# A decoder layer: the fourth projection of the delta output's gate, from the feature stage to the front of the fill products

## The chip, the cores and the metric

The kernel runs on one core of a Trainium2 chip. Its engines are TensorE (matrix products, PE in the rows, with PEld for its weight loads), VectorE (DVE), ScalarE (ACT), GpSimd (POOL) and SyncE (SP, which issues most DMAs). Each runs its own instructions in program order, and they wait for each other by semaphores. The metric is the device time of one execution in microseconds (us), the median of several runs. The kernel before takes 2868.61 us, median of 3 runs from 2867.28 to 2873.4.

## The reference

One layer for 2048 tokens of width 1024. The input is normalised and modulated; one combined projection gives the attention's q, k and v, the delta rule's q, k and v, its beta and decay, its output gate `dn_z`, and two branch gates. Branch A is attention in a window of 128 with 8 heads; branch B is a gated delta rule in chunks with a triangular solve. The part that matters here:

```python
aq, ak, av, dn_qkv, dn_b, dn_a, dn_z, gate_a, gate_d = jnp.split(proj, split_idx, axis=-1)
...
o_dn = rms_norm(o_dn, dn_norm_g) * jax.nn.silu(
    dn_z.astype(F32).reshape(B, S, DN_HEADS, DN_VAL_DIM))
...
merged = jax.nn.sigmoid(gate_a) * y_attn + jax.nn.sigmoid(gate_d) * y_dn
return merged @ w_out
```

The merged branches are added to the input, and a SwiGLU layer of hidden width 2816 follows.

## The kernel before

**Blocks and units.** The tokens are worked in four blocks of 512 (`b` = 0 to 3; the text calls them blocks 0 to 3). A block's input projections and output products go by weight units of 128 x 1024. SyncE loads a unit into one of three raw buffers, ScalarE copies it to a rounded high part `w_hi` (L1074, `split`), and VectorE subtracts to get the low part `w_lo` (L1616). TensorE then makes 24 products of 128 x 512 for the unit (L2457, `by_feature`): eight blocks of the depth by three pairs of parts. The product lands in one of four banks, which ScalarE empties.

**Stages of a block.** First come the units of the delta rule's q, k and v with their convolution. Then comes the feature stage: attention's projection, the per-tile work on the delta rule's keys (`turn_features`, `key_grams`, VectorE's `key_products`), and the four projections of `dn_z`, one for each head (`z_unit(0)` to `z_unit(3)`), which ScalarE empties with a Silu into `z_act` (`z_out`, L1286). Then come the mixers: four slots `t` = 0 to 3, one for each tile of 128 tokens.

**The mixers' slots.** In each slot TensorE turns q and k (`turn_attention`, L2494 and L2495), makes the scores of two head groups (`score`, L2699), turns the probabilities (`turn_probs`, L2709) and multiplies by the values (`attend`, L2721). Between these short products stand fill products, so that TensorE has work while the other engines answer: `fill(n)` makes the next n products of the sixteen units of the two branch gates, in their order. After slots 0 and 1 a last `fill` brings the count up to a fixed total, 111 products for each slot.

**What the other engines do there.** VectorE prepares q and k of a tile in five steps (`prepare`, the last rotation is L1893): it sums squares, waits for GpSimd's power, multiplies and rotates. Then come the splits, the maxima of the scores (`max_scores`, L2048 to L2054) and in slots 0 and 1 the elimination that inverts 32 x 32 blocks (`sweep`, L2068 and L2071), 31 sweeps that are spread over the two slots. ScalarE copies the turned q and k (L1344), the scores (L1350), makes the exponentials (L1356) and scales by the reciprocal of their sum (L1364), which GpSimd makes (L979). It needs a table for Exp and another for Silu; where they alternate, a load of the table stands between. When the elimination ends, its result goes by DMA to an image in memory and back as `lc_t` and `lc_u`; slot 2 begins with `turn_attention` and `level_x` (L2741), which needs that image.

**After the mixers** come the branch products, the output product and, after every second block, the SwiGLU layer for two blocks at once. Order is set by the code of each engine; no scheduler moves anything, apart from the table loads, which the compiler puts in.

Of the kernel before, what the change touches and what calls it, by code (L numbers as in the profile page):

```python
# [61 lines left out]
U_Z = U_AT + 2 * (ATW // 256)  # L62
U_GATE = U_Z + 4
# [11 lines left out]
J_Z = J_AT + 2 * 3  # L75
J_GATE = J_Z + 4
# [162 lines left out]
def layer_program(nc, x, cond, pos, ada_w, ada_bc, g1, g2, qkg, sinks, a_log, dt_bias, conv_w,  # L239
# [24 lines left out]
    h_hi, o = at("h_hi", [P, KD, BLK], fp32r, zone1)  # L264
# [89 lines left out]
    for k in range(2):  # L354
        t, q = at(f"br_m{k}", [P, BLK], fp32, q)
# [12 lines left out]
    for k in range(T_RING):  # L368
        for kept, name in ((td_hi, "hi"), (td_lo, "lo")):
            t, o = at(f"td_{name}{k}", [P, BLK], fp32r, o)  # L370
# [5 lines left out]
    for k in range(3):  # L376
        t, o = at(f"sd_tmp{k}", [P, FW], fp32, o)
# [275 lines left out]
    with nc.Block() as block:  # L653
# [396 lines left out]
        def _(act):  # L1050
# [14 lines left out]
            def split(b, u):  # L1065

                s = slot(b, u)
                if b * U_PER + u >= NB * U_PER:
                    return
                act.wait_ge(w_loaded[s], 16 * ((b * U_PER + u) // RING + 1))  # L1070
                unit_used(b, u - RING)
                if b == 2 and u < RING:
                    act.wait_ge(p_used.sem, p_used.at(0, (229, 231, 227)[u]))
                act.activation(w_hi[s][:, :], w_raw[s][:, :], ACT.Copy).then_inc(w_high.sem, 1)  # L1074
# [159 lines left out]
            for b in range(NB):  # L1234
# [48 lines left out]
                def z_out(h):  # L1283

                    act.wait_ge(full.sem, full.at(b, J_Z + h + 1))
                    act.activation(z_act[:, h, :], bank(J_Z + h), ACT.Silu).then_inc(a_evac, 1)  # L1286
# [48 lines left out]
                split(b, U_GATE)  # L1335
                key_decays(3)
                z_out(2)
                split(b, U_GATE + 1)
                z_out(3)

                def keep_qk(t):

# [4 lines left out]
                def own_scores(t, g):  # L1347

                    act.wait_ge(scores.sem, scores.at(b, 2 * t + g + 1))
                    act.activation(by_parity(sc[:, 4 * g:4 * g + 4, 0:P]), halves(0), ACT.Copy).then_inc(own_copied.sem, 1)  # L1350

                def exponentials(t, g):

                    act.wait_ge(maxed.sem, maxed.at(b, 2 * t + g + 1))
                    for h in range(4 * g, 4 * g + 4):
                        last = act.activation(sc[:, h, :], sc[:, h, :], ACT.Exp, bias=a_mx[:, h:h + 1],  # L1356
                                              accum_out=a_sm[:, h:h + 1])
                    last.then_inc(exped.sem, 1)
# [27 lines left out]
                def gate_out(i):  # L1386
                    act.wait_ge(full.sem, full.at(b, J_GATE + i + 1))
                    act.activation(gates[:, i, :], bank(J_GATE + i), ACT.Copy).then_inc(a_evac, 1)
# [24 lines left out]
                    split(b, U_GATE + g + 2)  # L1413

                for t in range(2):
                    g = 4 * t
                    split_gate(g)
                    keep_qk(t)
                    if t == 0:
                        begin_inverse()  # L1420
                    own_scores(t, 0)
                    split_gate(g + 1)
                    exponentials(t, 0)
                    own_scores(t, 1)
                    normalise(t, 0)
                    gate_out(g)
                    squares(t + 1)
                    exponentials(t, 1)
                    normalise(t, 1)
                    split_gate(g + 2)  # L1430
                    gate_out(g + 1)
                    if t == 1:
                        end_inverse()
                    split_gate(g + 3)
                    gate_out(g + 2)
                    attention_out(t)
                    gate_out(g + 3)
                act.wait_ge(at_ssq.sem, at_ssq.at(b, 3))
                squares(3)
                for t in (2, 3):  # L1440
                    g, c = 4 + 2 * t, t - 2
# [134 lines left out]
        def _(dve):  # L1576
# [33 lines left out]
            def split(b, u):  # L1610

                s = slot(b, u)
                if b * U_PER + u >= NB * U_PER:
                    return
                dve.wait_ge(w_high.sem, b * U_PER + (u + 1))
                dve.tensor_tensor(w_lo[s][:, :], w_raw[s][:, :], w_hi[s][:, :].bitcast(fp32), ALU.subtract  # L1616
                                  ).then_inc(w_ready.sem, 1)
# [277 lines left out]
            for b in range(NB):  # L1895
# [53 lines left out]
                for c in range(DNT):  # L1949
# [16 lines left out]
                    for k in range(1, TAPS):  # L1966
                        dve.drain()
                        last = dve.scalar_tensor_tensor(a, qkv[:, c, k:k + BLK], taps[:, c, k:k + 1], a, ALU.mult, ALU.add)
# [60 lines left out]
                        key_norms(t + 1)  # L2029
                for step in range(5):  # L2030
                    prepare(b, 0, step)
                split(b, U_GATE + 1)

                def sink_column():
                    dve.drain()
# [90 lines left out]
                def split_gate(g):  # L2126

                    split(b, U_GATE + g + 2)

                first = 0  # L2130
                for t, (n0, n1, n2) in enumerate(((4, 5, 8), (4, 6, 4))):
                    g = 4 * t
                    if t == 0:
                        split_gate(g)
                    sink_column()
                    max_scores(t, 0)
                    if t:
                        split_gate(g)
                    if t == 0:
                        dve.wait_ge(begun.sem, begun.at(b, 1))  # L2140
                        dve.wait_ge(gathered.sem, gathered.at(b, 16 * NBASE))
                    sweeps(first, n0)
                    if t == 0:
                        split_gate(g + 1)
                    max_scores(t, 1)
                    if t:
                        split_gate(g + 1)
                    prepare(b, t + 1, 0)
                    sweeps(first + n0, n1)
                    if t:  # L2150
                        split_gate(g + 2)
                        sweeps(first + n0 + n1, n2)
                    for half in range(2):
                        split_probs(t, half)
                    if t == 0:
                        split_gate(g + 2)
                    for step in range(1, 5):
                        prepare(b, t + 1, step)
                    split_gate(g + 3)
                    if t == 0:  # L2160
                        sweeps(first + n0 + n1, n2)
                    first += n0 + n1 + n2
                for t in (2, 3):
                    g, c = 4 + 2 * t, t - 2
# [197 lines left out]
        def _(pe):  # L2362
# [82 lines left out]
            def by_feature(b, u, j, hi, lo, kk=range(KD), first=0, count=None):  # L2445


                s, n = slot(b, u), 3 * len(kk)
                count = n if count is None else count
                if first == 0:  # L2450
                    pe.wait_ge(w_ready.sem, w_ready.at(b, u + 1))
                    free_bank(b, j)
                for i in range(first, first + count):
                    k, part = kk[i // 3], i % 3
                    w = (w_lo if part == 2 else w_hi)[s][:, k * P:k * P + P]
                    r = (lo if part == 1 else hi)[:, k, :]
                    last = pe.matmul(bank(j), w, r, start=(i == 0), stop=(i == n - 1))  # L2457
                return last
# [89 lines left out]
            for b in range(NB):  # L2548
# [13 lines left out]
                if b == 0:  # L2562
                    for k in range(KD):
# [9 lines left out]
                        for c in range(2):  # L2573
                            last = by_feature(b, U_DN + c, c, h_hi, h_lo, first=3 * k, count=3)
# [10 lines left out]
                for c in range(2, DNT):  # L2585
                    feature_unit(U_DN + c, j_dn(c), h_hi, h_lo)
                    if c == 2:
                        pe.wait_ge(a_evac, emptied(b, J_BOTH + 2, "A"))
                        pe.sem_inc(alone, 1)
                        for t in range(NT):  # L2590
                            last = pe.matmul(mb[:, t * 8:t * 8 + 8], ba_sb[:, t * P:t * P + P], gather8[:, :], start=True, stop=True)
# [55 lines left out]
                def z_unit(h):  # L2647
                    feature_unit(U_Z + h, J_Z + h, h_hi, h_lo)

                token_half(U_AT, J_AT, 0)  # L2650
                for t in range(NT):
# [10 lines left out]
                        token_half(u + 2, j + 2, 0, (lambda: modulation_product(0)) if t == 0 else None)  # L2662
                    else:
                        z_unit(2 * t - 4)
                z_unit(3)

                left = [0]

                def fill(count):

                    count = min(count, 16 * 24 - left[0])
                    while count:
                        i, at_ = divmod(left[0], 24)
                        n = min(count, 24 - at_)
                        last = by_feature(b, U_GATE + i, J_GATE + i, h_hi, h_lo, first=at_, count=n)
                        if at_ + n == 24:
                            last.then_inc(full.sem, 1)
                        left[0] += n
                        count -= n
# [123 lines left out]
                for t in range(2):  # L2803
                    fill(12 if t == 0 else 6)
                    turn_attention(t)
                    fill(8)
                    score(t, 0)
                    fill(20)
                    score(t, 1)
                    fill(32)  # L2810
                    turn_probs(t)
                    fill(22 if t == 0 else 30)
                    attend(t)
                    fill(111 * (t + 1) - left[0])
                for t in (2, 3):
                    c = t - 2
                    turn_attention(t)
# [44 lines left out]
                turn_delta(2)  # L2862
                fill(12)
                delta_products(3)
                fill(16 * 24)
                turn_delta(3)

                def branch(i, side):
# [152 lines left out]
```

## Time and profile before

| | us |
|---|---|
| median of 3 runs | 2868.61 |
| lowest, highest run | 2867.28, 2873.4 |
| profiled execution, first to last instruction | 2869.9 |
| TensorE busy | 2827.2 |
| VectorE busy | 1815.7 |
| ScalarE busy | 1238.8 |
| GpSimd busy | 133.1 |

The profile is of one execution, and its span of 2869.9 us is the time that the page and the trace give for it. Its mean granted TensorE clock is 0.996 of full speed (2.4 GHz); a few stretches of some us show 0.50. TensorE's busy time counts products whose ends overlap the next start, so of two starts in a row the distance says how long a product holds the engine.

### The profile page before, as it was taken

To read this page: it belongs to the slowest core of one execution; us is meant where nothing else is said; L and a number is where in the kernel's file an instruction comes from. 1 tells how busy PE (TensorE), PEld (TensorE's weight loads), DVE (VectorE), ACT (ScalarE), POOL (GpSimd) and SP (SyncE) were. 2 spreads that over 40 slices of the span, in tenths; PEclk is the share of its full clock that TensorE was granted. 3 is DMA by queue.
4 is the path that set the end of the run, shared out by engine and by line. 5 is a ranking of instruction groups with operands and counts; after the bars stand their busy time and mean duration, and the time that the engine had idled before them with its cause. 6 is when DMAs were issued, how large, how long until landed. Compare 5 with 4: busy or idle time off the path is not lost.

```text
span 2869.9 us, 39887 instructions
## 1 busy us (share of the span) xinstructions
PE 2827.2 (99%) x14954; PEld 2329.4 (81%) x14954; DVE 1815.7 (63%) x3122; ACT 1238.8 (43%) x2232; POOL 133.1 (5%) x124
## 2 busy tenths in 40 slices
PE   9999999999999999999999999999999999999999
PEld 6887888977877888888889878788778888888887
DVE  5876566875687666657976666665757622223686
ACT  4554535554544333344445555355444311112343
POOL 0011000010020000000000110000100100000000
PEclk9999999999999999999999999999999999999999
DMA  7443353533448777785433334424343666677743
GB/s 303 158 140 101 129 177 117 189 101 105 161 165 317 294 290 294 291 341 192 136 119 107 120 99 137 148 89 151 81 141 122 223 239 232 242 246 265 298 135 102
DMA packets 222511, 523.51 MB, mean 182 GB/s; under 512 B 43248, under 2 KB 43504, under 8 KB 213360
## 3 DMA queue, kind: packets, MB, share of 16 engines
q1 hardware_dynamic: 173344, 423.40, 44.2%
q10 hardware_dynamic: 48976, 97.56, 9.0%
q8 instruction: 120, 1.97, 0.3%
q14 instruction: 71, 0.58, 0.1%
HBM read 362.03 MB, written 158.86 MB: 182 GB/s over the span
## 4 chain that ended last, share of the span: by engine, by line
PE 85%; DVE 6%; ACT 3%; DMA 2%; DVEq 2%; issue 1%; SPq 1%; POOL 0%; ACTq 0%
PE gb L2457 26%; PE mb L2501 22%; PE gb L2501 19%; PE gb L2882 5%; PE gb L2487 4%; PE mb L2726 2%; PE mb L2699 1%; PE mb L2721 1%; PE mb L2627 1%; ACT sc L1364 1%; DVE tmp_c L2068 1%; DVE w_lo L1616 1%; DVE inv_c L2071 1%; DMA ada_buf<-in_ada_w 1%; DVE a_mx L2052 1%
## 5 line engine op out<-in xcount | busy, mean ns | idle before, releaser
L2457 PE MATMUL gb<-h_hi,w_hi 128*128 128x512 f32 x1024 | 407.6, 398 | 3.9 <-DVE w_lo L1616 3.4
L2457 PE MATMUL gb<-h_lo,w_hi 128*128 128x512 f32 x1024 | 405.7, 396 | 0.0
L2457 PE MATMUL gb<-h_hi,w_lo 128*128 128x512 f32 x1024 | 405.7, 396 | 0.0
L2501 PE MATMUL mb<-t_hi,fw_both 128*128 128x512 f32 x1056 | 349.7, 393 | 9.6 <-DVE t_lo L1794 5.5
L1616 DVE TENSOR_TENSOR w_lo<-w_raw,w_hi 128x1024 fp32r<-128x1024 f32 x216 | 262.7, 1219 | 79.8 <-ACT w_hi L1074 78.9
L1074 ACT ACTIVATE w_hi<-w_raw 128x1024 fp32r<-128x1024 f32 x216 | 228.0, 1055 | 87.9 <-PE gb L2882 40.7
L2501 PEld LDWEIGHTS mb<-t_hi,fw_both 128*128 128x128 f32 x1056 | 199.9, 189 | 54.9 <-DVE t_lo L1794 8.1
L2457 PEld LDWEIGHTS gb<-h_hi,w_hi 128*128 128x128 f32 x1024 | 192.7, 188 | 52.9 <-issue 7.3
L2457 PEld LDWEIGHTS gb<-h_lo,w_hi 128*128 128x128 f32 x1024 | 192.8, 188 | 42.6 <-issue 4.8
L2457 PEld LDWEIGHTS gb<-h_hi,w_lo 128*128 128x128 f32 x1024 | 192.7, 188 | 39.9
L2501 PE MATMUL gb<-td_hi,fw_both 128*128 128x512 f32 x704 | 219.6, 390 | 0.3 <-DVE td_lo L1783 0.2
L2501 PE MATMUL mb<-t_lo,fw_both 128*128 128x512 f32 x528 | 206.9, 392 | 0.0
L1140 ACT ACTIVATE td_hi<-td_raw 128x512 fp32r<-128x512 f32 x154 | 96.5, 627 | 167.1 <-DMA td_raw<-scratch_hid 64.3
L2501 PE MATMUL mb<-td_hi,fw_both 128*128 128x512 f32 x528 | 163.4, 389 | 0.0
L1148 ACT ACTIVATE snap<-mb 128x512 f32<-128x512 f32 x88 | 52.4, 597 | 250.2 <-PE mb L2501 249.5
L2501 PEld LDWEIGHTS gb<-td_hi,fw_both 128*128 128x128 f32 x704 | 132.2, 188 | 28.8 <-issue 1.6
L1845 DVE TENSOR_TENSOR c_sum<-gb,snap 128x512 f32<-128x512 f32 x88 | 60.3, 687 | 148.7 <-PE gb L2501 148.2
L1783 DVE TENSOR_TENSOR td_lo<-td_raw,td_hi 128x512 fp32r<-128x512 f32 x154 | 105.7, 687 | 70.3 <-ACT td_hi L1140 70.0
L2501 PE MATMUL gb<-td_lo,fw_both 128*128 128x512 f32 x352 | 137.0, 389 | 0.0
L2501 PEld LDWEIGHTS mb<-t_lo,fw_both 128*128 128x128 f32 x528 | 99.9, 189 | 20.5
L2501 PE MATMUL gb<-t_hi,fw_both 128*128 128x512 f32 x352 | 115.4, 389 | 0.9 <-DVE t_lo L1798 0.9
L2501 PE MATMUL mb<-h_hi,fw_both 128*128 128x512 f32 x352 | 116.3, 390 | 0.0
(370 smaller groups left out, 5962.1 us busy)
## 6 DMA issues: line engine op xcount, KB each, us to landing
w_raw<-in_wstream SPq DMA_DIRECT2D x216, 512.0 KB, 3.6
scratch_parts<-fw_both ACTq DMA_DIRECT2D x154, 512.0 KB, 4.0
fw_both<-scratch_parts SPq DMA_DIRECT2D x154, 512.0 KB, 4.6
scratch_hid<-spill SPq DMA_DIRECT2D x22, 1792.0 KB, 7.4
td_raw<-scratch_hid SPq DMA_DIRECT2D x154, 256.0 KB, 2.9
ada_buf<-in_ada_w SPq DMA_DIRECT2D x24, 1024.0 KB, 7.7
w_raw<-in_wgate SPq DMA_DIRECT2D x34, 512.0 KB, 8.1
wq<-in_wdown SPq DMA_DIRECT2D x8, 1280.0 KB, 11.0
```

Of the source, the lines that this page charges most:

```text
L1074: act.activation(w_hi[s][:, :], w_raw[s][:, :], ACT.Copy).then_inc(w_high.sem, 1)
L1140: act.activation(td_hi[step % T_RING][:, :], td_raw[k][:, :], ACT.Copy).then_inc(t_high.sem, 1)
L1148: act.activation(snap[k][i % 2][:, :], bank_of(i, p), ACT.Copy).then_inc(gate_acts.sem, 1)
L1364: last = act.activation(sc[:, h, 0:P], sc[:, h, 0:P], ACT.Copy, scale=a_sm[:, h:h + 1])
L1616: dve.tensor_tensor(w_lo[s][:, :], w_raw[s][:, :], w_hi[s][:, :].bitcast(fp32), ALU.subtract).then_inc(w_ready.sem, 1)
L1783: dve.tensor_tensor(td_lo[k][:, :], td_raw[raw_slot(step)][:, :], td_hi[k][:, :].bitcast(fp32), ALU.subtract).then_inc(t_ready.sem, 1)
L1845: dve.tensor_tensor(c_sum[k][i % 2][:, :], bank_of(i, p), other[i % 2][:, :], ALU.add).then_inc(gate_sums.sem, 1)
L2457: last = pe.matmul(bank(j), w, r, start=(i == 0), stop=(i == n - 1))
L2487: last = pe.matmul(pair(j)[:, t, :], l, w, start=first, stop=final, skip_group_check=True)
L2501: done = pe.matmul(out, w, (lo if part == 1 else hi)[:, tile, :] if tile is not None else (lo if part == 1 else hi), start=(first and part ...
L2726: last = pe.matmul(out[:, h, :], lhs(h), rhs(h), start=True, stop=True)
L2882: last = pe.matmul(bank(j), w, r, start=(k == 0 and part == 0), stop=(k == 3 and part == 2))
```

## The change

The unit of the fourth projection of `dn_z` is no longer multiplied at the end of the feature stage. It becomes the first of the fill units, so there are 17 of them, and the fixed total after slots 0 and 1 goes from 111 to 123 for each slot. The counts of the single `fill` calls stay. ScalarE's Silu of that projection moves behind the first exponentials of slot 0, and the splits of the first four gate units move one place later on ScalarE and VectorE, with one more at the start of slot 1.

```diff
@@ scalar
                 z_out(2)
-                split(b, U_GATE + 1)
-                z_out(3)
...
                 for t in range(2):
-                    g = 4 * t
+                    g = 4 * t - (t == 0)
+                    if t:
+                        split_gate(3)
                     split_gate(g)
...
                     exponentials(t, 0)
+                    if t == 0:
+                        z_out(3)
                     own_scores(t, 1)
                     normalise(t, 0)
-                    gate_out(g)
+                    gate_out(4 * t)
@@ vector
                 for step in range(5):
                     prepare(b, 0, step)
-                split(b, U_GATE + 1)
...
-                    g = 4 * t
-                    if t == 0:
-                        split_gate(g)
+                    g = 4 * t - (t == 0)
+                    split_gate(3 if t else g)
                     sink_column()
                     max_scores(t, 0)
@@ tensor
-                z_unit(3)
...
-                    count = min(count, 16 * 24 - left[0])
+                    count = min(count, 17 * 24 - left[0])
...
-                        last = by_feature(b, U_GATE + i, J_GATE + i, h_hi, h_lo, first=at_, count=n)
+                        last = by_feature(b, U_Z + 3 + i, J_Z + 3 + i, h_hi, h_lo, first=at_, count=n)
...
-                    fill(111 * (t + 1) - left[0])
+                    fill(123 * (t + 1) - left[0])
...
-                fill(16 * 24)
+                fill(17 * 24)
```

On TensorE, around slot 0's `turn_attention` in block 0, the kernel before has this (`w_hi1` and `w_lo1` are the first gate unit's parts, `w_hi0` and `w_lo0` those of the fourth projection's unit):

```order
L2457 MATMUL gb<-h_hi_58,w_lo1_56 128x512
L2494 MATMUL mb<-ident_183,qk_69 128x128 x4
L2495 MATMUL mb<-ident_183,qk_69 128x128
L2457 MATMUL gb<-h_hi_58,w_hi1_53 128x512
L2457 MATMUL gb<-h_lo_59,w_hi1_53 128x512
```

And the changed kernel has this at the same place:

```order
L2457 MATMUL gb<-h_hi_58,w_lo0_55 128x512
L2494 MATMUL mb<-ident_183,qk_69 128x128 x4
L2495 MATMUL mb<-ident_183,qk_69 128x128
L2457 MATMUL gb<-h_hi_58,w_hi0_52 128x512
L2457 MATMUL gb<-h_lo_59,w_hi0_52 128x512
```

The transposes stand 24 products nearer to the feature stage, inside the fourth projection instead of inside the first gate unit.

On ScalarE, from the first scores of slot 0 to its second exponentials (`sc` holds the scores, `a_sm` their sums, `z_act` the Silu of `dn_z`), the kernel before has this:

```order
L1350 ACTIVATE sc_111<-mb 128x2x2x128
L1074 ACTIVATE w_hi1_53<-w_raw1_50 128x1024
L1356 ACT_TABLE_LOAD
L1356 ACTIVATE sc_111,a_sm_242<-sc_111,a_mx_241 128x129 x4
L1350 ACTIVATE sc_111<-mb 128x2x2x128
L1364 ACTIVATE sc_111<-sc_111,a_sm_242 128x128 x4
L1388 ACTIVATE gates_60<-gb 128x512
L1290 ACTIVATE at_sq_104<-proj_68 128x640
```

And the changed kernel, whose line numbers are two lower here:

```order
L1348 ACTIVATE sc_111<-mb 128x2x2x128
L1074 ACTIVATE w_hi0_52<-w_raw0_49 128x1024
L1354 ACT_TABLE_LOAD
L1354 ACTIVATE sc_111,a_sm_242<-sc_111,a_mx_241 128x129 x4
L1286 ACT_TABLE_LOAD
L1286 ACTIVATE z_act_87<-gb 128x512
L1348 ACTIVATE sc_111<-mb 128x2x2x128
L1362 ACTIVATE sc_111<-sc_111,a_sm_242 128x128 x4
L1386 ACTIVATE gates_60<-gb 128x512
L1290 ACTIVATE at_sq_104<-proj_68 128x640
L1354 ACT_TABLE_LOAD
L1354 ACTIVATE sc_111,a_sm_242<-sc_111,a_mx_241 128x129 x4
```

The Silu of the fourth projection has come in between, and with it two table loads: eight more rows on ScalarE in the four blocks. The orders of SyncE and GpSimd are the same in both kernels.

## Rows read from the trace of the kernel before

**Rows 1.** Part 1 of the page: busy us (share of the span) xinstructions.

```profile
PE 2827.2 (99%) x14954; PEld 2329.4 (81%) x14954; DVE 1815.7 (63%) x3122; ACT 1238.8 (43%) x2232; POOL 133.1 (5%) x124
```

**Rows 2.** The waits of TensorE: waited for, us in total, times, longest.

```profile
PE mb L2741 <- DMA lc_u<-scratch_u: 6.0, 4, 1.8
```

**Rows 3.** TensorE's timeline, block 1, ends of slots 1 and 2: start us, us, what.

```profile
633.80 0.39 PE L2457 MATMUL gb<-h_hi,w_lo 128*128 128x512 f32 x1
634.78 0.50 PE L2457 MATMUL gb<-h_hi,w_hi 128*128 128x512 f32 x1 [0.59 <-DVE w_lo L1616]
...
636.71 0.27 PE L2495 MATMUL mb<-ident,qk 128*128 128x128 f32 x1
638.46 0.56 PE L2741 MATMUL mb<-lc_t,lc_nt 32*32 32x32 f32 x16 [1.47 <-DMA lc_u<-scratch_u]
...
663.37 0.27 PE L2495 MATMUL mb<-ident,qk 128*128 128x128 f32 x1
663.58 0.59 PE L2741 MATMUL mb<-lc_t,lc_nt 32*32 32x32 f32 x16
```

**Rows 4.** TensorE's timeline, starts of slot 0, block 1 and then block 2.

```profile
560.76 0.48 PE L2457 MATMUL gb<-h_hi,w_hi 128*128 128x512 f32 x1
...
574.48 0.60 PE L2494 MATMUL mb<-ident,qk 128*128 128x128 f32 x4
...
1607.34 0.60 PE L2494 MATMUL mb<-ident,qk 128*128 128x128 f32 x4
```

**Rows 5.** VectorE's timeline, slot 0 of block 1, then of block 2.

```profile
568.47 0.82 DVE L1874 TENSOR_TENSOR qk<-proj,a_rs 128x640 f32<-128x640 f32 x1 [2.07 <-POOL a_rs L955]
...
571.13 0.23 DVE L1893 TENSOR_TENSOR qk<-rot_c,rot_s 128x80 f32<-128x80 f32 x1
...
586.37 0.17 DVE L2054 TENSOR_SCALAR a_mx<-a_mx 128x4 f32<-128x4 f32 x1
...
1604.81 0.23 DVE L1893 TENSOR_TENSOR qk<-rot_c,rot_s 128x80 f32<-128x80 f32 x1
```

**Rows 6.** ScalarE's timeline, slot 0 of block 1.

```profile
571.95 0.60 ACT L1286 ACTIVATE z_act<-gb 128x512 f32<-128x512 f32 x1 [3.89 <-PE gb L2457]
...
579.36 1.06 ACT L1074 ACTIVATE w_hi<-w_raw 128x1024 fp32r<-128x1024 f32 x1 [0.57 <-PE gb L2457]
580.44 1.28 ACT L1356 ACT_TABLE_LOAD   x1
...
583.20 0.19 ACT L1356 ACTIVATION_READ_ACCUMULATOR sc<-sc,a_mx 128x1 f32 x1
584.03 0.60 ACT L1350 ACTIVATE sc<-mb 128x512 f32<-128x512 f32 x1 [0.64 <-PE mb L2699]
585.17 1.28 ACT L1364 ACTIVATE sc<-sc,a_sm 128x128 f32<-128x128 f32 x4 [0.54 <-POOL a_sm L979]
...
586.84 0.73 ACT L1290 ACTIVATE at_sq<-proj 128x640 f32<-128x640 f32 x1
...
588.92 0.19 ACT L1356 ACTIVATION_READ_ACCUMULATOR sc<-sc,a_mx 128x1 f32 x1
590.32 1.28 ACT L1364 ACTIVATE sc<-sc,a_sm 128x128 f32<-128x128 f32 x4 [1.21 <-POOL a_sm L979]
```

**Rows 7.** TensorE's timeline, transposes of slot 0's probabilities, blocks 0 and 1.

```profile
204.16 0.65 PE L2709 MATMUL mb<-ident,sc 128*128 128x128 f32 x4 [0.33 <-ACT sc L1364]
...
591.31 1.03 PE L2709 MATMUL mb<-ident,sc 128*128 128x128 f32 x8
```

**Rows 8.** Stretches behind `level_x`, blocks 1, 2: us, busy (x) by engine, PEclk, DMA, GB/s.

```profile
638.46:662.94 24.48, 22.70 (x195) 18.01 (x196) 13.58 (x32) 12.33 (x39) 3.72 (x4) 1.00 0.44 130
1671.26:1698.84 27.58, 25.79 (x195) 20.71 (x196) 13.57 (x32) 12.34 (x39) 3.41 (x4) 0.88 0.40 116
```

**Rows 9.** Stretches in the SwiGLU layer: an idle TensorE and the time behind it.

```profile
863.70:867.30 3.60, 0.42 (x3) 0.04 (x1) 3.35 (x7) 3.06 (x4) 0.00 (x0) 1.00 0.59 229
867.70:871.10 3.40, 3.40 (x10) 2.63 (x9) 3.12 (x6) 2.06 (x4) 0.00 (x0) 0.50 0.37 139
```

More of the change, by code:

```diff
@@ L1430, in _ @@
                     split_gate(g + 2)
-                    gate_out(g + 1)
+                    gate_out(4 * t + 1)
                     if t == 1:
@@ L1434, in _ @@
                     split_gate(g + 3)
-                    gate_out(g + 2)
+                    gate_out(4 * t + 2)
                     attention_out(t)
-                    gate_out(g + 3)
+                    gate_out(4 * t + 3)
                 act.wait_ge(at_ssq.sem, at_ssq.at(b, 3))
```

## The prediction

> **What bounds the kernel now.** Part 1 of the page comes first: the reader is to see TensorE busy for 2827.2 of the 2869.9 us span, with no other engine over 63% [rows 1]. TensorE runs its instructions in program order, so the time is the sum of its products, its waits and its slower clock; the change leaves the set of products as it is and alters only waits and clock. So I read next what TensorE waits for. In the stretch that the change touches, one wait leads the list: the first product of the triangular solve (`level_x`, L2741) waits for the image of the inverse, four times in the kernel, 6.0 us in all [rows 2]. Last I read the stretch itself in time on TensorE, VectorE and ScalarE, in block 1 (the second block of 512 tokens), where every link of the chains has a row; the other blocks repeat it.
>
> **What is removed.** In block 1 the inverse reaches TensorE late. One weight unit starts 0.98 us after the product ahead of it instead of 0.23, so 0.75 is lost, and `level_x` starts 1.75 after the last transpose where the same pair without a wait takes 0.21, so 1.54 is lost [rows 3]. The profile's idle of 1.47 for the latter is smaller because a product's end overlaps the next start by some 0.07. The weight wait stands in all four blocks, 4 x 0.75 = 3.0; the image waits are 6.0 + 4 x 0.07 = 6.3. Together 9.3 us can go, if the change gives the inverse at least that much more time ahead of `level_x`. It puts none of the 24 products of the moved unit behind `level_x`; what it can do is start slot 0's chain earlier against them.
>
> **What is added, first wait.** Before, 60 products of one length stand between 560.76 and 574.48, so 0.2287 us each: the third projection (24), the fourth (24), and 12 of the first gate unit; then slot 0's transposes start [rows 4]. Now 36 stand there, and TensorE arrives 24 x 0.2287 = 5.5 us earlier, at 569.0. But the rows to be transposed are written by VectorE, which ends them at 571.13 + 0.23 = 571.4 [rows 5]. That chain (key products, sums of squares, 2.07 us of waiting for GpSimd's power, six multiplies) hangs on nothing that the change moves: the only VectorE instruction that leaves this place is a weight split that stood behind it. So TensorE waits 571.4 - 569.0 = 2.4 us. Nothing else runs on TensorE then, since it takes the next product only in order; behind it queue the first eight fill products and slot 0's scores. In block 2 the margin is smaller: rows ready at 1604.81 + 0.23 = 1605.0, transposes at 1607.34 [rows 4, 5], 2.3 us of slack against 5.5, so 3.2 us. Block 0 repeats block 1 and block 3 repeats block 2. Sum 2 x 2.4 + 2 x 3.2 = 11.2 us. Bounds: 0 if VectorE were 2.4 to 3.2 earlier, for which I see no reason, and the full 11.2.
>
> **What is added, second wait.** Slot 0 thus starts 574.5 - 571.4 = 3.1 us earlier, not 5.5. On ScalarE the fourth Silu moves behind the first exponentials, and the order shows two more table loads: Silu before it, Exp again after it. One takes 1.28 [rows 6]. Working block 1: the weight copy that waits for the first 24 fill products comes at 579.4 - 3.1 = 576.3 and ends at 577.4. Exp's load ends at 578.6. The four exponentials end 583.20 + 0.19 - 581.72 = 1.7 later, at 580.3. Silu's load brings 581.6, the Silu itself (0.6, of which 0.1 overlaps the next) 582.1. The second scores' copy starts there, where the shift alone would have put it at 584.0 - 3.1 = 580.9. From it to the squares is 586.84 - 584.03 less the 0.54 waited for the reciprocal, now long ready: 2.3, so 584.4. Squares end at 585.0, Exp's second load at 586.3, the exponentials at 588.0. VectorE's maxima aren't the bound: they end 586.37 + 0.17 - 584.03 = 2.5 behind the start of that copy [rows 5], at 584.6. The reciprocal costs 590.32 - 589.11 = 1.2, the four scalings 1.28: the probabilities are ready at 590.5. TensorE gets to their transposes at 591.3 - 3.1 = 588.2, does the first four in 0.5, and waits 1.8 us for the second four [rows 7]. In block 0 some 0.5 start to start is already lost there (0.33 idle in the row), so 1.3. Sum 1.3 + 3 x 1.8 = 6.7 us. Bounds: 0, if the loads fell wholly into ScalarE's gaps, to 2 x 1.28 x 4 = 10.2.
>
> The row shows 1.28 for a load, and the next instruction starts 0.01 behind it. The Trainium skill, page "ScalarE: Activation LUTs", section "Rules for kernel authors", says to do all of one table set before switching, which speaks against this edit; its section "What ACT_TABLE_LOAD costs" adds a drain and comes to about 2.66 us a switch. By that figure the second wait would be 2 x 1.4 longer in each block, an estimate of some 11 us more in all; the row has no such drain, and I keep the row.
>
> **Whether the old waits go.** After slot 0, 12 of the 24 moved products are done (2.7 us), so slot 1 starts 2.4 + 1.8 - 2.7 = 1.5 us later than before in block 1, and VectorE, which idles for slot 1's first scores, resumes its eliminations from there: the image comes 1.5 later, at 640.0. TensorE gets to `level_x` at 636.7 + 0.2 + 4.2 - 0.75 = 640.4. Both old waits are gone, with 0.4 to spare, which is little; each later 0.1 would be paid once.
>
> **What costs nothing.** SyncE's and GpSimd's orders are unchanged. ScalarE has one more weight copy (1.06) ahead of slot 1's scores; it ends as that slot's transposes do, and eight fill products (2 us) stand before the scores. The weight splits moved by one unit are each done over 2 us ahead of their products. If that cover went, each would cost up to its 1.2.
>
> **The clock.** In block 2 the stretch from `level_x` to slot 3's transposes takes 27.58 us at a granted clock of 0.88, in block 1 24.48 at 1.00 [rows 8]: the image wait of block 2, the longest at 1.8, was followed by a fall to the half level (1.2 GHz) that cost 3.1 us. In three blocks shorter ones had none. That wait goes, so -3.1. Against it stand the new waits of 2.4 and 3.2. Wherever TensorE idled over 3 us the clock fell: 3.2 us idle of 3.6, then 3.4 us at 0.50 [rows 9], and a second pair like it. So each new wait lies between those that had a fall and those that had none; I take a fall in two blocks. Its cost lies between 0, hidden by the second wait that follows it, and the 3.1 of block 2; I take 1.2, since half of 3.4 us is 1.7 and part of that lies ahead of a wait that absorbs it: +2.4.
>
> **Sum.** 11.2 + 6.7 - 9.3 = +8.6; -3.1 + 2.4 for the clock: +7.9 us. On the profiled span that is 2877.8. The span is 1.3 above the median of the three runs, 2868.61, and inside their scatter; on the median it is 2876.5.
>
> **Rivals.** *Reloads hidden.* Table loads need no input and might run entirely inside ScalarE's waits, so that the second wait isn't there: 8.6 - 6.7 - 3.1 + 2.4 = +1.2, 2870. For it: before, Exp's load ran ahead of the wait for the maxima. Against: in the new chain ScalarE has no wait at either load.
> *Faster.* Slot 0's first transposes are not late, because VectorE's rows come by 569.0 in block 1; then only the old waits and the fall go: -9.3 - 3.1 = -12.4, 2856. It decides at 2.4 us (3.2 in blocks 2 and 3) in front of those transposes. For it: ScalarE and VectorE have less to do in the feature stage. Against: both pieces that leave stand behind the rows in the order of their engines [rows 5, 6].
> *Falls everywhere.* Each new wait brings a fall that nothing hides: 8.6 - 3.1 + 4 x 3.1 = +17.9, 2886. Page "TensorE: Matmul & The Clock Gate" of the Trainium skill, section "What's actually happening", says that the slow clock is the default and activity releases it, which would make it of this kind; the trace agrees that only waits precede the falls.
>
> **How the numbers follow.** Forecast 0.58, reloads hidden 0.20, faster 0.12, falls everywhere 0.10. What a measurement can tell from no change is about 0.2%, 5.7 us, so the limit for slower is 2874.3, and the forecast, whose own range is 2872 to 2881, lies partly below it. Slower: 0.9 of the forecast and all of the falls, 0.62; same: the rest of the forecast, and most of the hidden reloads, with some of the faster case where only part of the waits stays, 0.27; faster 0.11. The range 2869 to 2883 holds the forecast, most of the hidden reloads and the lower part of the falls.
>
> **What would show it.** Right: slot 0's transposes in every block wait for VectorE's `qk`, 2.4 and 3.2 us; the second four transposes of slot 0's probabilities wait 1.8 for ScalarE; ScalarE's loads flank the fourth Silu; L2741's wait for the image and the weight wait before it are gone; the stretch behind `level_x` in block 2 is back to 24.5. Wrong: no wait at the first transposes, or image waits that are still there.

## The result, and the profile after

The changed kernel takes 2880.07 us, median of 7 runs from 2878.78 to 2882.63. The kernel before, run beside it, takes 2869.99 (7 runs, 2867.28 to 2873.79): a ratio of 1.0029, 95% interval 1.0019 to 1.0038. A later pair, run beside x9 and x10, gave 2880.16 (10 runs) against 2873.94 (20 runs), 1.0022 [1.0012, 1.0031]. Both intervals lie above 1: the change makes the kernel slower, by 6 to 10 us. Two slow runs, one of x8 (3499.74 us) and one of the kernel before beside x5 to x8 (4696.39), are left out of the ratios below and shift the medians by 0.4 us at most. The forecast was 2876.5, with a range of 2869 to 2883.

The profiled execution spans 2878.2 us, 8.3 more than before. Part 1 of its page, which answers [rows 1]:

```profile
PE 2826.8 (98%) x14954; PEld 2329.2 (81%) x14954; DVE 1815.7 (63%) x3122; ACT 1248.8 (43%) x2240; POOL 132.7 (5%) x124
```

TensorE's work is the same, and it is busy for no longer: what was added is waiting (51.4 us of the span not busy, 42.7 before). ScalarE has eight more instructions and 10 us more, which is eight table loads of 1.28. The list of TensorE's waits (waited for, us in total, times, longest) answers [rows 2]; the image wait at `level_x` isn't in it any more, and two others lead:

```profile
PE mb L2494 <- DVE qk L1895: 10.9, 4, 3.1
PE mb L2708 <- ACT sc L1362: 8.1, 8, 1.5
...
PE gb L2457 <- DVE w_lo L1618: 1.9, 5, 1.0
```

TensorE's timeline in block 1 (start us, us, what, idle before) at slot 0's transposes, at the second four transposes of its probabilities, and at `level_x`; the last row here is block 2's first transposes:

```profile
568.42 0.39 PE L2457 MATMUL gb<-h_hi,w_lo 128*128 128x512 f32 x1
571.13 0.63 PE L2494 MATMUL mb<-ident,qk 128*128 128x128 f32 x4 [2.32 <-DVE qk L1895]
...
589.57 0.60 PE L2708 MATMUL mb<-ident,sc 128*128 128x128 f32 x4
591.71 0.66 PE L2708 MATMUL mb<-ident,sc 128*128 128x128 f32 x4 [1.54 <-ACT sc L1362]
...
641.30 0.27 PE L2495 MATMUL mb<-ident,qk 128*128 128x128 f32 x1
641.50 0.59 PE L2740 MATMUL mb<-lc_t,lc_nt 32*32 32x32 f32 x16
...
1609.51 0.63 PE L2494 MATMUL mb<-ident,qk 128*128 128x128 f32 x4 [3.14 <-DVE qk L1895]
```

The first wait is 571.13 - 568.42 - 0.23 = 2.48 us start to start, and 2.49, 3.30 and 3.30 in the other blocks. The second is 591.71 - 589.57 less four transposes of 0.11: 1.7 in each block, against 0.5 in block 0 alone before. `level_x` follows its transposes after 0.20: no image wait.

VectorE at the same place, and ScalarE through slot 0, both in block 1:

```profile
570.75 0.23 DVE L1895 TENSOR_TENSOR qk<-rot_c,rot_s 128x80 f32<-128x80 f32 x1
570.90 1.22 DVE L1618 TENSOR_TENSOR w_lo<-w_raw,w_hi 128x1024 fp32r<-128x1024 f32 x1
```

```profile
577.59 1.06 ACT L1074 ACTIVATE w_hi<-w_raw 128x1024 fp32r<-128x1024 f32 x1 [0.58 <-PE gb L2457]
578.67 1.28 ACT L1354 ACT_TABLE_LOAD   x1
...
581.64 1.28 ACT L1286 ACT_TABLE_LOAD   x1
582.93 0.60 ACT L1286 ACTIVATE z_act<-gb 128x512 f32<-128x512 f32 x1
583.43 0.59 ACT L1348 ACTIVATE sc<-mb 128x512 f32<-128x512 f32 x1
...
586.31 1.28 ACT L1354 ACT_TABLE_LOAD   x1
587.60 0.41 ACT L1354 ACTIVATE sc<-sc,a_mx 128x129 f32<-128x129 f32 x1
...
590.38 1.28 ACT L1362 ACTIVATE sc<-sc,a_sm 128x128 f32<-128x128 f32 x4 [1.12 <-POOL a_sm L979]
```

VectorE ends its rows at 570.98 with nothing between them and the chain that [rows 5] shows; the split that left the feature stage stood behind them and still does. On ScalarE the two loads of the Silu and its return stand back to back with the work, with no idle ahead of either, and the reciprocal's wait is the one of [rows 6].

The windows (us, busy by engine, PEclk, DMA share, GB/s) behind `level_x` in blocks 1 and 2 answer [rows 8]; the other two are the 5 us from slot 0's first transposes in blocks 1 and 2:

```profile
571.13:576.13 5.00, 5.00 (x29) 3.91 (x29) 1.17 (x2) 1.96 (x4) 0.00 (x0) 0.66 0.59 140
641.50:665.98 24.48, 22.68 (x195) 18.10 (x195) 13.57 (x32) 13.04 (x41) 3.44 (x4) 1.00 0.40 127
...
1609.51:1614.51 5.00, 5.00 (x29) 3.79 (x29) 1.17 (x2) 1.96 (x4) 0.00 (x0) 0.66 0.53 136
1679.48:1704.01 24.53, 22.78 (x196) 18.09 (x196) 13.57 (x32) 13.10 (x41) 3.43 (x4) 1.00 0.46 129
```

The fall of the granted clock behind `level_x` in block 2 is gone (27.58 us at 0.88 before, 24.53 at 1.00 now), and two falls have come right behind the first waits of blocks 1 and 2, where the mean over 5 us is 0.66.

### The profile page after: what moved, and what is told of

The parts are those of the page before. It is cut to its first block, busy times and chain, and to the rows that moved or that the text cites. A ratio compares the mean times of both kernels' runs of the same rounds, so it can differ in the third digit from the quotient of the medians.

```text
span 2878.2 us, 39895 instructions
## 1 busy us (share of the span) xinstructions
PE 2826.8 (98%) x14954; PEld 2329.2 (81%) x14954; DVE 1815.7 (63%) x3122; ACT 1248.8 (43%) x2240; POOL 132.7 (5%) x124
## 4 chain that ended last, share of the span: by engine, by line
PE 82%; DVE 7%; ACT 6%; DVEq 2%; issue 1%; DMA 1%; POOL 1%; SPq 0%; ACTq 0%
PE gb L2457 23%; PE mb L2501 22%; PE gb L2501 19%; PE gb L2881 5%; PE gb L2487 4%; PE mb L2725 2%; PE mb L2698 1%; ACT sc L1362 1%; PE mb L2720 1%; ACT sc L1354 1%; ACT w_hi L1074 1%; PE mb L2627 1%; DVE tmp_c L2069 1%; DVE w_lo L1618 1%; DVE inv_c L2072 1%
## 5 line engine op out<-in xcount | busy, mean ns | idle before, releaser
L2501 PE MATMUL mb<-t_hi,fw_both 128*128 128x512 f32 x1056 | 350.4, 393 | 10.1 <-DVE t_lo L1796 5.7
L1785 DVE TENSOR_TENSOR td_lo<-td_raw,td_hi 128x512 fp32r<-128x512 f32 x154 | 105.8, 687 | 70.4 <-ACT td_hi L1140 70.0
```

What stands on the lines that cost most here:

```text
L1785: dve.tensor_tensor(td_lo[k][:, :], td_raw[raw_slot(step)][:, :], td_hi[k][:, :].bitcast(fp32), ALU.subtract).then_inc(t_ready.sem, 1)
L2501: done = pe.matmul(out, w, (lo if part == 1 else hi)[:, tile, :] if tile is not None else (lo if part == 1 else hi), start=(first and part ...
```

## The experiments

Medians are compared with the kernel before that ran on the same chip (2874.02 for x1 to x4, 2873.08 for x5 to x8, 2873.94 for x9 to x11) and with the changed kernel's 2880.1, which both of its comparisons gave. Where an expectation starts from a time near 2870, its difference is what is tested.

**One new wait at a time.** x1 takes the loads away from the chain: the fourth Silu goes ahead of slot 0's exponentials.

```diff
@@ scalar, slots 0 and 1
+                    if t == 0:
+                        z_out(3)
                     exponentials(t, 0)
-                    if t == 0:
-                        z_out(3)
```

> The changed kernel, with the fourth Silu ahead of slot 0's first exponentials, so that both extra table loads go. Theory (the loads make the second wait): the wait at the transposes of slot 0's probabilities falls from 1.7 us in a block to 0.4, the first wait stays at 2.4 to 3.3, and the kernel comes to 2875 (5 us below the changed one). Rival (that wait comes from slot 0's start against the fill products, whatever ScalarE loads): it stays at 1.7 and the time at 2880.

It took 2874.54 (11 runs), 1.0005 [0.9996, 1.0014] of before, 5.6 less than the changed kernel. TensorE's waits in x1:

```profile
PE mb L2494 <- DVE qk L1895: 10.9, 4, 3.1
...
PE mb L2708 <- ACT sc L1362: 1.9, 4, 0.5
```

The second wait is back to what it was before the change, the first is untouched. x2 instead starts VectorE's chain earlier: the squares' sums go ahead of the last tile's key products.

```diff
@@ vector, feature stage
+                    if t == NT - 1:
+                        prepare(b, 0, 0)
                     key_products(t)
...
-                for step in range(5):
+                for step in range(1, 5):
                     prepare(b, 0, step)
```

> The changed kernel, with VectorE's sum of squares for slot 0 ahead of the last tile's key products, so that GpSimd's power runs beside them and the turned rows are ready some 3 us earlier. Theory (the first wait is VectorE's rows): that wait is gone in blocks 0 and 1 and at most 0.3 us in blocks 2 and 3, the falls of the clock behind it go too, the second wait stays at 1.7: 11.5 + 3.1 = 14.6 less, 2865.5. Rival (something else holds slot 0, a weight unit or the gathered blocks): another wait takes its place and the time stays above 2872.

2866.21 (10 runs), 0.9974 [0.9965, 0.9983] of before, 13.9 less than the changed kernel. L2494 is gone from its list of waits and ScalarE's row stays:

```profile
PE mb L2710 <- ACT sc L1362: 7.7, 7, 1.6
```

x3 has both edits.

> Both edits on the changed kernel. If the two waits are separate, the savings add: 2880 - 14.6 - 5.2 = 2860, 10 us below the kernel before, with no wait over 0.5 us in front of the solve. If they share a cause or slot 1's image becomes late again, less than 15 us of the 20 come.

2859.79 (5 runs), 0.9952 [0.9939, 0.9964]: faster than both kernels. Its timeline in block 1, VectorE's last rotation, then TensorE at slot 0's transposes and at `level_x`:

```profile
565.28 0.24 DVE L1895 TENSOR_TENSOR qk<-rot_c,rot_s 128x80 f32<-128x80 f32 x1
```

```profile
566.10 0.40 PE L2459 MATMUL gb<-h_hi,w_lo 128*128 128x512 f32 x1
566.34 0.60 PE L2496 MATMUL mb<-ident,qk 128*128 128x128 f32 x4
...
633.12 0.27 PE L2497 MATMUL mb<-ident,qk 128*128 128x128 f32 x1
633.32 0.59 PE L2742 MATMUL mb<-lc_t,lc_nt 32*32 32x32 f32 x16
```

The rows are ready 0.8 ahead of TensorE; the first wait and the image wait aren't there, and the second is back to the 0.6 of block 0 alone. So the old waits were worth taking away; what cost more was the two new ones. x6 asks whether x2's edit is a gain of its own: it is made in the kernel before.

> The kernel before, with VectorE's sum of squares early as in x2. Theory (there TensorE reaches slot 0 over 2 us after the rows, so earlier rows are worth nothing): 2870, within 1 us. Rival (earlier rows help by themselves, and x2's gain isn't the first wait): 5 us or more below 2870.

2872.97 (11 runs), 0.9997 [0.9988, 1.0006]: no change. Earlier rows help only a TensorE that comes early.

**The loads alone.** x4 is the kernel before with only the Silu moved behind slot 0's first exponentials; the projection's products stay.

> The kernel before, with only the fourth Silu moved behind slot 0's first exponentials; products and splits stay where they were. Theory (two table loads on ScalarE's chain cost by themselves): a wait of 1.7 to 1.8 us at the second transposes of slot 0's probabilities, the old image waits unchanged, 6.7 us more, 2877. Rival (the loads fall into ScalarE's gaps, which are wider here): no wait, 2870.

2884.1 (5 runs), 1.0032 [1.0019, 1.0044], 10.1 slower: more than I expected. The second wait is there as in the changed kernel (1.73 in each block, so 1.24 + 3 x 1.73 = 6.4 more than before), and the image waits stay. Its list of waits, and the windows behind `level_x` in blocks 0 to 3:

```profile
PE mb L2710 <- ACT sc L1363: 8.2, 8, 1.6
PE mb L2742 <- DMA lc_u<-scratch_u: 6.0, 4, 1.6
```

```profile
251.93:276.41 24.48, 22.70 (x175) 18.41 (x177) 12.22 (x28) 10.62 (x37) 2.68 (x3) 0.86 0.35 101
644.57:669.05 24.48, 22.73 (x175) 18.39 (x177) 12.23 (x28) 10.61 (x37) 2.63 (x3) 0.86 0.32 99
1682.20:1706.68 24.48, 22.70 (x194) 17.99 (x195) 13.59 (x32) 12.29 (x39) 3.77 (x4) 1.00 0.46 131
2067.71:2092.19 24.48, 22.68 (x175) 18.41 (x177) 12.22 (x28) 10.60 (x37) 2.61 (x3) 0.86 0.34 99
```

Three blocks have a fall behind the image wait where the kernel before showed one: two more at 2.95 each make 5.9. With the 6.4 that is 12.3, where the profiled spans differ by 13.3 and the medians by 10.1. How many blocks have one differs between profiles; x10 below looks at that.

**Cover for the first wait.** x5 gives TensorE 14 more fill products ahead of slot 0's transposes (`fill(26 if t == 0 else 6)` for 12).

> The changed kernel, with 26 instead of 12 fill products ahead of slot 0's transposes (the total after the slot stays 123, so 14 fewer at its end). Theory (the move is dear only because too little work stands before the rows are ready): the first wait is gone or under 0.3 us, its falls of the clock too, the second wait stays, slot 1 starts 1.0 us earlier than in the kernel before and the image is just in time: 2865. Rival (the 24 products' head start is what removes the image waits): these come back at 1 to 1.5 us a block and the time stays near 2870.

2867.5 (10 runs), 0.9977 [0.9968, 0.9986], 12.6 less than the changed kernel and near the theory. L2494 is gone from its list of waits, the second wait is 5.4 in all, and of the image waits 0.2 is left, in block 2 alone. x8 adds x1's edit to it.

> The changed kernel with 26 products ahead of slot 0's transposes and the Silu ahead of the first exponentials. Theory: neither new wait is left, 2880 - 14.6 - 5.2 = 2860. Rival: the head start is too short for the inverse, image waits of about 1 us a block come back, 2864.

2869.0 (11 runs), 0.9982 [0.9973, 0.9991]: 9 us more than I expected, and no better than x5. Its list of waits has a new leader:

```profile
PE gb L2457 <- DVE w_lo L1618: 9.0, 9, 2.1
```

With 14 more products done early, the next fill in slot 0 reaches the second unit's low part before VectorE has written it: 1.7 to 2.2 us in each block. In x5 that wait was 0.5 to 0.9, since the second wait stood in front of it: one wait had taken the other's place.

**What idling does to the clock.** x7 put needless 128x128 products in front of slot 0's transposes, to keep TensorE at work while it waits.

> The changed kernel, with 20 (blocks 0 and 1) or 27 (blocks 2 and 3) needless products of 128 x 128 in front of slot 0's transposes, which fill the first wait with work. Theory (the idle wait is what drops the clock there): no fall to half speed in slot 0 in any block, everything else the same, 3 us less than the changed kernel where it falls twice, 2877. Rival (the falls don't hang on the wait): falls stay and the time is 2880.

2887.91 (5 runs), 1.0051 [1.0038, 1.0063], 7.8 more than the changed kernel. The experiment was mis-sized. Its products in block 0:

```profile
179.47 4.63 PE L2689 MATMUL mb<-ident 128*128 128x128 f32 x40
```

Each counts as two rows, so twenty took 4.5 us for a wait of 2.5, and 27 took 6.0 for 3.3: 2 x 2.0 + 2 x 2.7 = 9.4 too much. Slot 0 has no falls in its profile (-2.8), three of 0.8 stand some 10 us behind `level_x` (+2.4): together +9.0 for the profile, where the medians show 7.8. x9 has ten and fifteen of them (the wait for `ada_read` holds them back until the earlier contents of their bank have been read; with it the wait that is left in front of the transposes is under 0.1):

```diff
@@ tensor, turn_attention, t == 0
+                        if b < 2:
+                            pe.wait_ge(ada_read, 8 + 4 * b)
+                        for _ in range(10 if b < 2 else 15):
+                            pe.matmul(m(2)[:, 0, :], ident[:, :], ident[:, :], start=True, stop=True)
                     turn_qk(b, t)
```

> The changed kernel with needless products of 128x128 in front of slot 0's transposes again, but in the right number: in x7_warm twenty of them took 4.46 us (0.223 each, two passes of 0.11), nearly twice the wait that they stood for, so ten (blocks 0 and 1) and fifteen (blocks 2 and 3) fill 2.2 and 3.2 to 3.3 us, about the waits of 2.5 and 3.3. TensorE is then busy through the first wait, and the slots start no later than in the changed kernel. Theory (the idle first wait is what brings the falls of the clock in slot 0): no fall in slot 0 in any block, third projection to level_x takes the same 79.4 to 80.2 in all four blocks (instead of 81.1 and 81.6 in two), and about 3 us less than the changed kernel run beside it: a ratio to the kernel before of about 1.002. Rival (the falls come by chance or from the fill products themselves): two or so falls in slot 0 as before, and no difference to the changed kernel.

2878.78 (11 runs), 1.0018 [1.0009, 1.0026], against 2880.16 for the changed kernel on the same chip. TensorE in block 1, and the 5 us from slot 0's transposes in blocks 1 and 2:

```profile
568.71 2.39 PE L2689 MATMUL mb<-ident 128*128 128x128 f32 x20
571.10 0.66 PE L2494 MATMUL mb<-ident,qk 128*128 128x128 f32 x4
```

```profile
571.10:576.10 5.00, 5.00 (x35) 4.02 (x36) 1.74 (x3) 2.62 (x6) 0.00 (x0) 1.00 0.54 133
1607.04:1612.04 5.00, 5.00 (x37) 4.00 (x36) 1.67 (x3) 2.66 (x6) 0.00 (x0) 1.00 0.47 131
```

The transposes start as in the changed kernel (571.10 for 571.13), and no fall follows in any block: from them to `level_x` takes 68.6 to 68.9 in all four, where the changed kernel takes 68.6 in blocks 0 and 3 and 70.4 and 70.0 in blocks 1 and 2. By medians the gain is 1.4 us, and the two intervals overlap, so the time alone doesn't settle it. x11 is the changed kernel again, for a second profile.

> The changed kernel once more, for a second profile and for its time on the chip of the run beside it. If the falls in slot 0 belong to the first wait, there is again one in each of one to four of the blocks, just behind that wait, and none right behind level_x, where the image wait is gone. If they are scattered by chance over the kernel, they stand elsewhere in this profile. Time about 1.003 of the kernel before.

It has two falls in slot 0 again, but in blocks 2 and 3, with none in block 1 and none behind `level_x`. Blocks 2 and 3:

```profile
1607.42:1612.42 5.00, 5.00 (x28) 4.05 (x29) 1.17 (x2) 1.96 (x4) 0.00 (x0) 0.66 0.56 136
1995.36:2000.36 5.00, 5.00 (x29) 3.92 (x29) 1.16 (x2) 1.96 (x4) 0.00 (x0) 0.66 0.62 147
```

Over the three profiles with a first wait (the two of the changed kernel, and x1) 5 of 12 such waits were followed by a fall. In the six profiles of variants without it (x2, x3, x5, x7, x8, x9) none of 24 starts of slot 0 had one. So in slot 0 the falls go with the idle wait. Which wait gets one differs between two profiles of one kernel; of the six waits with 3.1 to 3.2 us idle (blocks 2 and 3) four had one, of the six with 2.3 idle one. x10 is the kernel before again.

> The kernel before once more, one look for a second profile. My sum credited one fall behind level_x (3.1 us, block 2) because the first profile showed one. x6 and x4, which keep the image waits, showed three each. If that number varies from run to run, this profile has one to four such falls, in other blocks than block 2; if block 2 is special (its wait is the longest), it is there again and alone.

Behind `level_x`, blocks 2 and 3:

```profile
1671.57:1696.05 24.48, 22.67 (x187) 18.31 (x189) 13.54 (x32) 11.23 (x37) 2.64 (x3) 0.93 0.40 110
2056.64:2081.12 24.48, 23.18 (x191) 18.35 (x192) 13.59 (x32) 11.59 (x38) 2.97 (x4) 0.93 0.37 107
```

Each has a fall, but they are of two kinds. Block 2's begins 2.6 us behind the start of `level_x` and costs 1.5, half of what it cost in the first profile. Block 3's begins 10.05 us behind it and costs 0.9, and what stands right ahead of it are two waits of slot 2's products for VectorE (TensorE's timeline, then the 10 us from `level_x` and the stretch at half clock):

```profile
2063.95 0.65 PE L2726 MATMUL mb<-lc_t,lc_nt 64*64 64x64 f32 x8 [0.38 <-DVE lc_r L2091]
2065.51 1.16 PE L2699 MATMUL mb<-kT,qT 64*128 64x128 f32 x16 [0.92 <-DVE a_mx L2054]
```

```profile
2056.64:2066.64 10.00, 8.70 (x103) 6.88 (x103) 6.16 (x17) 2.01 (x5) 0.81 (x1) 1.00 0.77 234
2066.69:2070.09 3.40, 3.40 (x12) 2.36 (x13) 1.61 (x3) 2.98 (x14) 1.01 (x1) 0.50 0.07 29
```

So of four image waits in each, the first profile, x10, x6 and x4 had 1, 1, 3 and 3 with a fall right behind, 8 of 16. Block 2 isn't special: in x6 and x4 it is the one block without. The eight waits with a fall idled for 1.45 to 1.77 us, the eight without for 1.18 to 1.58. The falls of 0.8 in x1 (block 2), x2 (block 0), x5 (block 3) and x7 (blocks 0 to 2) stand where x10's block 3 has its own, 1.2 to 1.4 us behind the start of the product that waited 0.92 for `a_mx`.

**All runs together.** Each run lists its span and its mean granted clock, so span x (1 - clock) is the full-speed time that the clock withheld, whether TensorE had work then or not, good to about 1 us in a mean:

| kernel (runs) | mean span | withheld | the rest |
|---|---|---|---|
| before (20) | 2872.1 | 11.6 | 2860.5 |
| after again, x11 (10) | 2879.0 | 9.5 | 2869.5 |
| x9, busy first wait (11) | 2876.9 | 6.5 | 2870.4 |
| before, beside x1 to x4 (20) | 2871.8 | 12.1 | 2859.8 |
| x1, second wait as before (11) | 2873.0 | 11.8 | 2861.3 |
| x2, no first wait (10) | 2864.3 | 5.4 | 2858.9 |
| x3, no new waits (5) | 2857.8 | 7.4 | 2850.4 |
| x4, before with the loads (5) | 2880.6 | 14.4 | 2866.2 |

The change adds 9.0 at full speed and gives 2.1 back by the clock. x9 leaves the rest within 1 us of x11's and withholds 3.0 less: the falls of the first wait. x3, which differs from x1 by the first wait, has 10.9 less of the rest and withholds 4.4 less. x4 has 6.4 more of the rest than its kernel before, which is its second wait, and withholds 2.3 more.

## Why the prediction was right

The forecast case came, and its sum was +7.9 against +8.3 in the profiled span. Without the clock's two terms the sum was 8.6, and the means of all runs give 9.0 at full speed, so the waits were priced rightly. That the two totals lie 0.4 apart is in part luck: two profiles also differ in stretches that the change does not touch. Block 0's feature stage begins 1.9 us earlier in the second (the first `turn_features`, L2627, at 114.36 before and 112.50 after), and the time from `level_x` in block 1 to block 2's feature stage is 1.3 longer. Step by step:

**First wait.** Predicted 2 x 2.4 + 2 x 3.2 = 11.2; measured 2.49 + 2.48 + 3.30 + 3.30 = 11.6. VectorE's chain hung on nothing that moved; x2, which moves it, takes the wait away, so the cause is shown.

**Second wait.** Predicted 6.7; measured 4 x 1.7 less the 0.5 of before in block 0 = 6.3. The chain on ScalarE has the predicted lengths, but all of it stands about 1.3 later than I wrote (the last load ends at 587.6, not 586.3). The cause is the fall, since its start, the weight copy, waits for TensorE's fill products; in x11, whose block 1 has no fall, that load ends at 586.35. x1 shows that the order of the Silu makes this wait. The Trainium skill's page "ScalarE: Activation LUTs", section "What ACT_TABLE_LOAD costs", puts a switch at about 2.66 us with a drain. No row here has that: the load takes 1.28, the next instruction starts 0.01 behind it, and a wait of 1.7 came of it, where the prediction's estimate from that figure would be 1.8 + 2.8 = 4.6.

**Old waits.** Predicted -9.3: both are gone, the image waits of 6.2 start to start and the weight waits of 4 x 0.75. I had `level_x` at 640.4 in block 1; it came at 641.50 with a fall in slot 0, and at 639.97 in x9 without one. The margin is as small as I wrote: in x9's block 2 `level_x` starts 0.36 behind the last transpose instead of 0.20, a remnant of the image wait.

**The clock.** Predicted -3.1 + 2.4 = -0.7; the profile has -3.1 + 2.8, and the runs' mean -2.1. Two falls in slot 0 were right in number, with some luck: x11 has two as well, but x1 with the same four waits has one. That the clock fell wherever TensorE idled over 3 us held in the first profile, but not in all: block 3's first wait in the changed kernel idled for 3.14 with no fall, and so did a wait of 3.2 in x3's SwiGLU layer. The size of a fall was wrong: I took 1.2, "hidden" in part by the second wait, but block 1's `level_x` comes 641.50 - 639.97 = 1.5 later than x9's. The second wait hides none of it because both of its sides are late by the same fall: TensorE's fill products stand ahead of ScalarE's chain too. And the -3.1 was read from one profile: in x10 that block's fall cost 1.5, and in x6 and x4 the falls stood in the other blocks; the mean of the runs carries the term, not one block.

**The anchor.** The sum was put on a median of three runs, 2868.61. Beside x11 the kernel before has 2873.94 over 20 runs, and its single runs in the two sets lie between 2867.28 and 2878.65; they follow the clock: beside x11, spans of 2867.5 and 2870.3 at 0.998, of 2874.2 to 2876.7 at 0.994. So the first pair shows +10.1 and the second +6.2 for one change, and the profile's +8.3 lies between them.

**Rivals.** Reloads hidden: no, x1 and x4 show the loads' wait. Faster: no, the wait at the first transposes is there in all blocks; with x2's edit this rival comes true in part. Falls everywhere: 5 of 12, and 1.3 to 1.6 each, not 3.1.

## What to carry to other kernels

Work moved out of a stretch brings what follows it forward only as far as the next chain allows: before moving, follow each input of the first instruction behind the gap back to an engine that does not get faster, and start that chain earlier too (x2 and x3: the same move plus two edits of order, 0.9952 instead of 1.0029). When an operation with another table moves between two groups of one table, look for a place where that table is still loaded; ahead of the first group it added no load here and left a second wait of 0.6 us in block 0 alone (x1). A filler for a wait is sized from its own duration on the chip (x7), and fill products that are done early are missing where a later wait needs them (x8).

## What the runs showed of the hardware

In the changed kernel, in its variants and in the kernel before, every fall of TensorE's clock to the half level (1.2 GHz) in the mixers begins at the end of a wait or within 2.6 us of it. A first wait of 2.5 to 3.3 us was followed by one in 5 of 12 cases, a wait with 1.2 to 1.8 idle at `level_x` in 8 of 16, and the wait of 0.9 for `a_mx` in slot 2, which every kernel here has, in 7 of 52. Behind the second wait of slot 0, with 1.5 to 1.6 idle, none stands in 24 cases (both profiles of the changed kernel, x2, x4, x7 and x9). So the length of a wait doesn't tell by itself whether a fall follows, and what else decides it stays open. The fall lies mostly on the products that run after the wait (a mean of 0.66 over the 5 us from slot 0's transposes). It costs 1.3 to 1.6 us behind the first wait, 1.5 to 3.1 behind the image wait and 0.8 to 0.9 behind that for `a_mx`. A needless float32 product of 128x128 took two rows and 0.22 us, where a transpose of the same shape took 0.11.
